# Key norms of latent attention: products with keys on partitions, squares summed on VectorE instead of by matmuls with ones, and a new order of the work

**Profile.** The page is one execution under the profiler, slowest core; times in us unless marked ns, Lnnn a source line. Parts: engine busy times, 40 slices in busy tenths (PEclk is TensorE's granted clock), DMA queues, the critical chain, the costliest instruction groups (busy, mean ns, idle before and its releaser), DMA issues.

```text
span 912.5 us, 21978 instructions; the slowest of 8 cores (904.6 to 912.5 us)
## 1 busy us (share of the span) xinstructions
PE 826.2 (91%) x6693; PEld 515.8 (57%) x6796; DVE 422.3 (46%) x740; ACT 704.7 (77%) x1332; POOL 183.2 (20%) x284
## 2 busy tenths in 40 slices
PE   3596899999988888999999999999999999999987
PEld 1263455545676777667566666655555555566633
DVE  2469688878688873644112100124324414401076
ACT  3474677867667778888999999978877886899936
POOL 3000000000056775645321220120010002001200
PEclk9798899999998999999999999999999999999999
DMA  7994011008076544420392000000130132110002
GB/s 153 217 175 137 1 48 48 1 1 139 2 117 117 94 80 79 80 46 2 62 160 94 2 2 1 2 1 2 70 128 1 70 128 94 70 36 2 2 1 93
DMA packets 14366, 58.37 MB, mean 64 GB/s; under 512 B 2224, under 2 KB 2352, under 8 KB 10672
## 3 DMA queue, kind: packets, MB, share of 16 engines
q0 software_dynamic: 5616, 31.26, 19.7%
q1 hardware_dynamic: 8640, 25.70, 8.2%
HBM read 77.70 MB, written 8.39 MB: 94 GB/s over the span
## 4 chain that ended last, share of the span: by engine, by line
PE 76%; DMA 6%; issue 6%; ACT 5%; DVE 4%; POOL 2%; SPq 0%; ACTq 0%; DVEq 0%; POOLq 0%; another core or an unknown queue 0%
PE bk L1106 13%; PE bk L1092 13%; PE bk L1090 12%; PE bk L941 7%; PE bk L1168 6%; PE bk L1048 5%; PE bk L1141 5%; PE bk L952 4%; DMA wo_zc<-w_zc 3%; PE bk L1049 3%; DMA turns_i<-pos_own 2%; ACT pt L1366 2%; PE bk L1179 1%; POOL pt L1717 1%; PE bk L1062 1%
## 5 line engine op out<-in xcount | busy, mean ns | idle before, releaser
L1366 ACT ACTIVATE pt<-bk,rstdk 128x512 bf16<-128x512 f32 (+3 forms) x640 | 369.4, 627 | 44.8 <-PE bk L1106 23.1
L1106 PEld LDWEIGHTS bk<-Vp,pt 128*128 128x128 bf16 x2176 | 172.0, 98 | 124.5 <-issue 15.8
L1106 PE MATMUL bk<-Vp,pt 128*128 128x129 bf16 x2176 | 235.2, 220 | 5.0 <-POOL pt L1717 3.4
L1092 PE MATMUL bk<-QrT,KrT 128*128 128x512 bf16 (+3 forms) x638 | 220.2, 347 | 7.9 <-ACT pt L1366 3.8
L1090 PE MATMUL bk<-QpT,KcT 128*128 128x512 bf16 (+3 forms) x587 | 200.8, 343 | 4.8 <-ACT pt L1366 1.6
L1717 POOL TENSOR_TENSOR pt<-pt,maskb 128x256 bf16<-128x256 bf16 x128 | 87.2, 687 | 264.8 <-ACT pt L1366 262.2
L1653 DVE RECIPROCAL rsum<-bk 128x2 f32<-128x2 f32 x32 | 5.4, 169 | 199.0 <-PE bk L1106 198.8
L1090 PEld LDWEIGHTS bk<-QpT,KcT 128*128 128x128 bf16 x640 | 61.8, 97 | 35.9 <-issue 26.7
L1048 PE MATMUL bk<-w_kv,xk 128*128 128x192 bf16 x512 | 77.8, 248 | 2.8 <-ACT cst L1308 1.5
L1049 PE MATMUL bk<-xk 128*128 128x128 bf16 x512 | 76.3, 220 | 0.0
L1092 PEld LDWEIGHTS bk<-QrT,KrT 128*128 128x128 bf16 x640 | 61.9, 97 | 6.7
(11 more groups left out here) (183 smaller groups left out, 1316.1 us busy)
## 6 DMA issues: line engine op xcount, KB each, us to landing
xk<-x_kvT POOLq DMA_DIRECT2D x16, 1024.0 KB, 9.4
outT<-outst SPq DMA_DIRECT2D x32, 256.0 KB, 2.0
x<-x_resT SPq DMA_DIRECT2D x3, 2048.0 KB, 10.2
xo<-x_ownT SPq DMA_DIRECT2D x4, 1040.0 KB, 6.0
xo<-x_ownT SPq DMA_DIRECT2D x8, 260.0 KB, 7.3
xo<-x_ownT POOLq DMA_DIRECT2D x2, 1040.0 KB, 27.4
s_w_o<-w_o POOLq DMA_DIRECT2D x1, 2048.0 KB, 17.4
s_w_plg<-w_plg POOLq DMA_DIRECT2D x1, 2048.0 KB, 28.8
```

Of the source, the lines that this page charges most:

```text
L1092: pe.matmul(ps[:, c0:512], lhsT=KrT[:, kb * 128:(kb + 1) * 128], rhs=QrT[a][:, h, c0:512], start=False, stop=True).then_inc(*sig("s", a, b))
L1106: ins = pe.matmul(bank(use, a, h)[:, 256 * (q % 2):256 * (q % 2) + 129], lhsT=pt[:, b % NPT, 128 * q:128 * q + 128], rhs=Vp[:, kb, 0:129], ...
L1366: act.activation(out=pt[:, b % NPT, c0:512], in_=bank("S", a, b)[:, c0:512], func=AF.Exp, scale=rstdk[:, kb, h:h + 1], bias=0.0).then_inc( ...
```

**Timings so far.**

| | before |
|---|---|
| device time, median of 3 runs (lowest to highest) | 913.84 us (913.09 to 917.27) |
| profiled execution, its own time | 914.16 us |
| span in the trace, slowest core (all cores) | 912.5 us (904.6 to 912.5) |
| TensorE matmul busy | 826.2 us (91%) |
| ScalarE busy | 704.7 us (77%) |
| VectorE busy | 422.3 us (46%) |
| GpSimd busy | 183.2 us (20%) |
| mean granted TensorE clock, slowest core | 0.982 |
| squares of key products (L1341) | 64, first at 262.6 us, last at 438.5 us |

**Task.**

```python
kv = (rms_norm(c_kv, g_ckv) @ w_ukv).reshape(B, S, N_HEADS, NOPE_DIM + V_DIM)   # c_kv has 128 columns
k_nope, v = kv[..., :NOPE_DIM], kv[..., NOPE_DIM:]                              # 4 heads, 128 and 128
k = jnp.concatenate(
    [k_nope, jnp.broadcast_to(k_pe[:, :, None, :], (B, S, N_HEADS, ROPE_DIM))], axis=-1)
q = rms_norm(q, g_q)
k = rms_norm(k, g_k)          # one norm per key and head, over 128 + 64 columns
...
o_attn = causal_block_attention(q, k, v).reshape(B, S, ATTN_WIDTH)
```

**Change tried.** For each 128 keys one matmul now has the keys as its weights and all of w_uk (four heads, 512 columns) as what streams, so that PSUM holds keys on partitions and heads times columns behind each other. ScalarE squares it into one of two f32 buffers, VectorE sums each head's 128 squares into ssk, and adds the rotary part in place. The 16 matmuls with ones and their bank are gone. The planner's costs, its rests, how many steps of a kind may be open, and its lag have new values too, so that the order of the whole program and the places in PSUM are new.

```diff
@@ planner: costs, banks, what waits for what @@
-PACE = {PE: 0.94454, ACT: 0.89977, DVE: 0.94892, POOL: 1.12}
+PACE = {PE: 0.90323, ACT: 0.93978, DVE: 0.82066, POOL: 1.0888}
...
-               {ACT: 0.5}, {PE: 0.43}, {ACT: 1}, {PE: 0.43}, {PE: 0.35, ACT: 1}, {PE: 0.35}, {DVE: 0.3}, {ACT: 0.18},
+               {ACT: 0.5}, {PE: 0.43}, {ACT: 1}, {PE: 0.43, DVE: 1.25}, {ACT: 1}, {DVE: 1.25}, {DVE: 0.35}, {ACT: 0.18},
...
-         ("kv", 15): lambda a, b: [("ks", a, 0)],
...
-         ("kv", 17): lambda a, b: [("ks", a, 0)],
...
         elif st == 13:
-            after((one, 15))
-        elif st == 15:
             after((one, 16))
-        elif st == 17:
+        elif st == 14:
             after((one, 18))
...
-REST = {"xs": 0.21996, "uk": 1, "trq": 0, "kvw": 1, "cn": 1, "cv": 0, "q": -0.41758, "za": 0, "xkl": 14,
-        "kvs": 10, "trk": 1, "kv": 0.14323, "kr": 0, "end": 0, "s": 0.24522, "e": 0, "k": 0.57727, "v": 0,
-        "epw": 1, "wc": 0.78616, "out": 0}
-LIVE = {"cv": (13, 4), "q": (2, 4), "za": (1, 0), "kv": (8, 0), "wc": (8, 3), "out": (5, 4)}
-LAG = 0.33271
+REST = {"xs": 0.12377, "uk": 1, "trq": 0, "kvw": 4, "cn": 1, "cv": 0, "q": -0.39944, "za": 0, "xkl": 11,
+        "kvs": 2, "trk": 1, "kv": 0.035686, "kr": 0, "end": 0, "s": 0.12053, "e": 0, "k": 0, "v": 0, "epw": 0,
+        "wc": 0.83798, "out": 0}
+LIVE = {"cv": (20, 4), "q": (3, 4), "za": (1, 4), "kv": (5, 2), "wc": (6, 3), "out": (5, 4)}
+LAG = 0.37359
@@ buffers @@
-    sqk = A("sqk", [128, 4, 512], BF16)
+    sqk = [A("sqk%d" % i, [128, 4, 128], F32) for i in range(2)]
@@ TensorE @@
                     ins = pe.transpose(out=bankb("trc", a, 0)[:, s, :], in_=Vp[:, 4 * a + s, 0:128], identity=idb[:])
                 ins.then_inc(*sig("trc", a))
             elif kind == "kv" and st in (12, 14):
-                for h in (st - 12, st - 11):
-                    evacuated(pe, "kn", a, h)
-                    if h == 0:
+                for s in (st - 12, st - 11):
+                    evacuated(pe, "kn", a, s)
+                    if s == 0:
                         pe.wait_ge(*on("KcT", a, 0))
-                    pe.matmul(bank("kn", a, h)[:, :], lhsT=w_uk[:, h, :], rhs=KcT[:, a * 512:(a + 1) * 512],
-                              start=True, stop=True).then_inc(*sig("kn", a, h))
-            elif kind == "kv" and st in (15, 16):
-                if st == 15:
-                    evacuated(pe, "ks", a, 0)
-                for h in (2 * st - 30, 2 * st - 29):
-                    pe.wait_ge(*on("sqk", a, h))
-                    for s in range(4):
-                        ins = pe.matmul(bank("ks", a, 0)[:, 4 * s + h:4 * s + h + 1],
-                                        lhsT=sqk[:, h, 128 * s:128 * s + 128], rhs=ones_bf[:, 0:1], start=True,
-                                        stop=True)
-                    ins.then_inc(*sig("ks", a, h))
+                    at = a * 512 + 128 * s
+                    pe.matmul(bank("kn", a, s)[:, :], lhsT=KcT[:, at:at + 128], rhs=flat(w_uk[:]), start=True,
+                              stop=True).then_inc(*sig("kn", a, s))
             elif kind == "kr" and st == 5:
                 evacuated(pe, "trk", a, 0)
                 pe.wait_ge(*on("krd", a))
@@ ScalarE @@
                 elif st in (13, 15):
                     for s in (st - 13, st - 12):
                         act.wait_ge(*on("kn", a, s))
-                        if a:
-                            act.wait_ge(*on("ks", a - 1, s))
-                        act.activation(out=sqk[:, s, :], in_=bank("kn", a, s)[:, :], func=AF.Square).then_inc(
+                        if a or s >= 2:
+                            act.wait_ge(*on("ksr", *((a, s - 2) if s >= 2 else (a - 1, s + 2))))
+                        act.activation(out=flat(sqk[s % 2][:]), in_=bank("kn", a, s)[:, :], func=AF.Square).then_inc(
                             *sig("sqk", a, s))
                 elif st in (18, 19):
                     if st == 18:
@@ VectorE @@
                     dve.wait_ge(*on("r2", a))
                     tt(sscp[a % 4][:, 1, :], sscp[a % 4][:, 1, :], sscp[a % 4][:, 0, :], ALU.mult).then_inc(
                         *sig("ssc2", a))
+                elif st in (14, 16):
+                    if st == 14 and a:
+                        dve.wait_ge(*on("lnk", a - 1))
+                    for s in (st - 14, st - 13):
+                        dve.wait_ge(*on("sqk", a, s))
+                        dve.tensor_reduce(out=ssk[:, s, :], in_=sqk[s % 2][:], axis=AX.X, op=ALU.add).then_inc(
+                            *sig("ksr", a, s))
                 elif st == 17:
-                    dve.wait_ge(*on("ks", a, 3))
+                    dve.wait_ge(*on("ksr", a, 3))
                     dve.wait_ge(*on("ssc2", a))
-                    if a:
-                        dve.wait_ge(*on("lnk", a - 1))
-                    tt(ssk[:], bank("ks", a, 0)[:, 0:16].rearrange("p (s h) -> p s h", s=4),
-                       bc(sscp[a % 4][:, 1, :], 2, 4), ALU.add).then_inc(*sig("ssk2", a, 0))
+                    tt(ssk[:], ssk[:], bc(sscp[a % 4][:, 1, :], 2, 4), ALU.add).then_inc(*sig("ssk2", a, 0))
             elif kind == "kr" and st == 6:
                 dve.wait_ge(*on("trk", a))
                 dve.tensor_copy(out=KrT[:, a * 512:(a + 1) * 512].rearrange("p (a b) -> p a b", a=4),
```

More of the change, by code:

```diff
@@ L263 @@
              "zc": ("ze",), "cb": ("g1",), "ycs": ("lny",), "kva": ("cst",), "gram": ("gtmp",), "trc": ("KcT",),
-             "kn": ("sqk",), "trk": ("KrT",), "ks": ("ssk2",), "oa": ("oa_n",), "ob": ("ob_n",), "tro": ("OTb",), "uv": ("yo",), "ys": ("lnya",), "wo": ("x1",), "wc": ("x1c",),
+             "kn": ("sqk",), "trk": ("KrT",), "oa": ("oa_n",), "ob": ("ob_n",), "tro": ("OTb",), "uv": ("yo",), "ys": ("lnya",), "wo": ("x1",), "wc": ("x1c",),
              "xsum": ("lnb",), "S": ("pt",), "pg": ("eg1",), "pq": ("egs",), "pl": ("gm",)}
```

**Forecast.** TensorE was taken to bound the key stage (some 265 to 440 us). Sum: 913.8 - 7.7 (matmuls removed) - 1.5 (idle time) + 4.5 (reductions added) = about 909 us, range 899 to 920.

**Outcome.** Run time went down by 0.6%.

The changed kernel took 909.39 us in the median of 11 runs (905.77 to 912.05), against 915.25 us for the kernel before beside it. The ratio is 0.994, 95% interval [0.9918, 0.9961]: 0.6% less, about 5.5 us. The profiled execution took 906.71 us. Some executions of either kernel run several per cent longer at a lower granted clock on four of the cores; ratios, intervals and means over the cores leave them out.

What follows compares the result with a forecast made beforehand.

Steps and rivals of the forecast that it cites:

- The step that failed first: Key stage, TensorE: removing 256 closely overlapping one-column matmuls saves 7.7 us; idle time may bring it to 10.7 us.
- 43 us of reductions on VectorE: Key stage: 64 added reductions at 0.677 us, partly hidden because TensorE fills gaps with attention tiles; charged 4 to 5 us.
- The strongest way to slower: 250 to 350 us: VectorE becomes the limit, keys come later, 10 us or more exposed; 920 us; slower by over 0.5%: 0.23.
- The new order of the first 250 us: Work order in the first 250 us, ahead of the key stage: taken as neutral, no term in the sum.

**Why the prediction came out right in its time and wrong in how it got there.**

The forecast was 909 us, faster by 0.5%, and the measured time is 909.39 us, faster by 0.6%. The sum behind it does not hold: that it met the time is luck.

**The main cause.** The kernel gets faster by the new order of the work, without which the new operations lose. With these operations in the order of before, the kernel took 929.91 us (1.0135 of the kernel before); with the planner's old values it took 935.67 us (1.0201); in the new order it took 909.39 us (0.994). The new order does two things. It hides 40.7 us of reductions: summing 2 of 128 columns instead of all makes the old order 1.36% faster and moves keys and attention in the new one by 0.5 us. And it lets the shorter list of TensorE count: from the first key matmul to the last product with the values TensorE is busy 590.6 us instead of 595.7 on one core, while its idle time rises by only 1.3 us, so that this span is 3.8 us shorter; the tail, the rest of the kernel behind it, is 1.0 us shorter. That the removed load counts in this order is shown by putting 256 such matmuls back: the mean span of the cores over all runs goes from 903.5 to 906.5 us, with 909.9 us for the kernel before.

**The step that failed first: TensorE bounds the key stage, so 256 matmuls with ones, at 0.03 us each, give back 7.7 us, and a wait of some 1.5 us goes with them.** The spacing was about right: eight of them put into the changed kernel show 0.34 us, a first of 0.164 us and seven more, so 0.025 us each. The Trainium skill, page "TensorE: Matmul & The Clock Gate", section "Back-to-back issue gap", has an issue floor of about 25 ns for matmuls of 1 to 64 columns, which this row agrees with. Taken out of the old order, 240 of them were 5.7 us of busy time, 0.024 us each, a little under 0.03. The step from there to the end of the run failed. In the old order, with reductions of next to nothing in their place, the kernel took 917.26 us, ratio 0.9999: 5.7 us less busy time and 5.8 us more idle time in a key stage as long as before (190.6 against 190.5 us). TensorE was the busiest engine of the stage, but its busy time did not set the stage's length; 1.4 us of that idle time were waits for a PSUM bank that this version still kept for the sums. In the new order 256 such matmuls put back cost 1.7 us by the ratios, 3.0 us by the mean span of the cores and 3.6 us by the profiled spans of keys and attention, half of the forecast at best.

**43 us of reductions on VectorE cost 4 to 5 us.** Their length was right (0.676 us each against 0.677; the Trainium skill, page "VectorE: DVE Perf Modes", section "The perf-mode tier table (the rule you actually need)", says that this operation has only the base mode, so that the type would not change its length; no run here sums bf16, and the length itself is the trace's). Their cost is no property of the operation: 12.5 us in the old order (some of it through the bank that was kept, where TensorE waited 3.0 us for the sums), and in the new one 0.5 us by the span of keys and attention or 2.5 us by ratios whose intervals overlap. In the old order the waits are to be seen. ScalarE's root of the norms waited 10.8 us for the sums, where it had waited 1.1 us, squares waited 4.0 us for a buffer, TensorE waited 3.0 us for an eviction on VectorE that it had not waited for before, and its idle time in the key stage went from 18.0 to 34.5 us. In the changed kernel that root waits 1.6 us on the same core. TensorE does wait there for that eviction, 4.0 us, but still 3.2 us with near-empty reductions: this comes with the order and not with the sums.

**The strongest way to slower: VectorE becomes the limit in the first 100 us of the key stage, 920 us.** With the new operations in the order of before it comes to this, and worse: 930 us. VectorE was not full even so, with 150.7 us in the 202.8 us of that stage; its results were late at some points where ScalarE and TensorE, each in its planned order, waited for them. It does not happen in the changed kernel. A likely reason is that the new order has VectorE busy 72.8 us in these 100 us, reductions included, where the old one had it busy 77.8 without any (one core each): it spreads the key groups over 215.1 us instead of 190.5. The 936 us with the planner's old values are another matter: there the root waited only 1.5 us for the sums on core 1, and what made that order slow stays open.

**The new order of the first 250 us is neutral.** This holds roughly: the first key matmul starts at 239.7 us instead of 240.9 in the medians of the cores, and at 240.5 in a second execution. But the rest of the order got no term of its own, and it is the largest one: 2.0% between the new operations in the order of before and in their own. Three errors cancelled: a removal credited with 9.2 us that in the old order was worth 0, reductions charged with 4.5 us that cost 12.5 us there, and an order credited with 0 that was worth about 18 us to these operations.

**What stays open.** The gain divides into TensorE time removed and an order that is better in itself, by an estimate from the mean spans of the cores, into 3.0 and 3.4 us: the new order with both the reductions and 256 such matmuls still takes 906.5 us where the kernel before takes 909.9 (0.38% by the ratios [0.26, 0.51]). By the profiles these 3.4 us lie mostly outside keys and attention, whose span is level there (620.2 against 620.6 us), and the tail is 1.0 us shorter by itself (44.9 against 45.9 us in the medians of the cores). This is not the same as the old operations in the new order, which were not tried. Nor was it tried what the PSUM bank that is free now is worth to the new order.

**What to carry to other kernels.**

Busy time taken off the busiest engine is worth its length only where that engine does not wait for others in the stage: look at what happens to its idle time, which here grew by all that was removed until the order was made anew. Work added to an engine at 60 to 75% of a stage costs by where it stands in the queue, so price it by the waits of those who need its result, and move the steps in the same change. When the old order is kept for a test, free the buffers and banks too that the new operations no longer use, or their waits count in the result. When a diff changes operations and order together, run the operations in the old order, and the order with its load put back, before crediting either; milestones of the same work on all cores, and the mean over the cores, show 1 us where the slowest core scatters by 4 to 6 from run to run.

**What was not expected of the hardware.**

The one-column matmuls, spaced 0.025 us in a row, add 4.2 us of busy time for 256 (0.016 us each, on core 1), and some of it goes into gaps, where idle time fell by 1.6 us.

The tail, from the last product with the values to the end, is not equally long on the cores of one kernel. In the kernel before it took 45.8 or 45.9 us on six cores and 48.5 us on two. Both kinds have a gap in TensorE's work; behind it the granted clock fell on the two. Core 1 (48.5 us), then core 2 (45.9 us):

```profile
878.00:883.00 5.00, 3.23 (x16) 1.33 (x14) 4.89 (x11) 1.89 (x4) 0.00 (x0) 1.00 0.00 0
883.00:888.00 5.00, 3.98 (x10) 1.34 (x10) 1.52 (x4) 2.23 (x4) 0.00 (x0) 0.55 0.01 3
888.00:893.00 5.00, 5.00 (x20) 1.96 (x18) 1.38 (x2) 1.35 (x3) 0.00 (x0) 0.77 0.01 2
```

```profile
876.00:881.00 5.00, 3.23 (x16) 1.34 (x14) 4.89 (x11) 1.89 (x4) 0.00 (x0) 1.00 0.00 0
881.00:886.00 5.00, 3.77 (x17) 1.61 (x17) 1.52 (x4) 2.23 (x4) 0.00 (x0) 1.00 0.02 5
```

With the new operations in the order of before the tail took 47.1 to 48.8 us on all eight cores. In the new order, over the four profiled executions (the changed kernel twice, with near-empty reductions, and with 256 matmuls more), it took 44.8 to 45.0 us on 31 of 32 cores and 46.5 us on one. Tails of over 47 us are thus seen only outside the new order, and where the slowest core has one, its time is up to 3.6 us longer for that (48.5 against 44.9 us). That the order of the work is what keeps the clock up there is a pattern in these traces and was not tested.
